# A two-layer decoder trunk: the first mixer fed with an x turned by the host, and the norm factor moved behind the projections

## The diff under test

The host lays out x turned (`x_turned_in`), all column parameters as one array (`columns`), the `gr` columns of both layers, and the whole operands of the convolution on TensorE (`shift_taps`). The first mixer's products are made of x times the norm weight without the norm factor; x and the first unit are loaded and split in quarters. The factor, from the squares of x as rows, is applied where the products leave PSUM: per token as a scale of ScalarE's copies (V, G), and for the units with channels on partitions by a product with the factor spread over all partitions (`rb`) on VectorE (gr, CB, CA, Q, K). The spreading runs in the middle of CB0, the gate logits run in the middle of Q. VectorE's building of the six convolution operands goes, and so do the transposes of parameters and taps and GpSimd's loads of taps. The core of the diff:

```diff
@@ SyncE: loads
-            for t in range(TT):
-                sp.dma_start(X[:, t, :], x[0, P * t:P * (t + 1), :]).then_inc(x_ready[t], 16)
                 if n == 0:
-                    sp.dma_start(dst[:, 0:k // 2], src[:, 0:k // 2]).then_inc(first_half_raw, 16)
-                    sp.dma_start(dst[:, k // 2:], src[:, k // 2:]).then_inc(raw_ready[0], 16)
+                    for q in range(4):
+                        ks = slice(2 * q, 2 * q + 2)
+                        if q % 2:
+                            sp.dma_start(xt[:, ks, :], x_turned_in[:, ks, :]).then_inc(xt_ready[q], 16)
+                        sp.dma_start(dst[:, ks], src[:, ks]).then_inc((part_raw[0:3] + [raw_ready[0]])[q], 16)
...
+                    if l == 0 and j == 2:
+                        for t in range(TT):
+                            sp.dma_start(X[:, t, :], x[0, P * t:P * (t + 1), :]).then_inc(x_ready[t], 16)
+                        load_gate_up(0)
+                    if l == 0 and j == 3:
+                        sp.dma_start(shift_w[:].rearrange("p q b v j -> p (q b v j)"), shift_taps[0, 0]).then_inc(shift_w_ready[0], 16)
@@ ScalarE: beginning
-            square(0, 0)
...
+            for q in range(4):
+                act.wait_ge(xt_ready[q], 16)
+                for k in (2 * q, 2 * q + 1):
+                    ins = act.activation(t_hi[:, k, :], xt[:, k, :], ACT.Copy, scale=ln1_cols[:, k:k + 1])
+                ins.then_inc(t_hi_ready, 1)
+                act.wait_ge((part_raw[0:3] + [raw_ready[0]])[q], 16)
+                part = slice(UNIT // 4 * q, UNIT // 4 * (q + 1))
+                act.activation(w_hi[:, hi_slot(0), part], raw[0][:, part], ACT.Copy).then_inc([part_hi, hi_ready][q // 3], 1)
...
             hi(2)
+            for t in range(TT):
+                act.wait_ge(x_ready[t], 16)
+                square(0, t, acc[:].rearrange("p c t -> p (c t)"))
             mixer(0)
@@ VectorE: beginning
-            normalize(0, 0)
-            normalize(0, 1)
...
+            for q in range(4):
+                dve.wait_ge(t_hi_ready, q + 1)
+                for k in (2 * q, 2 * q + 1):
+                    ins = dve.scalar_tensor_tensor(out=t_lo[:, k, :], in0=xt[:, k, :], scalar=ln1_cols[:, k:k + 1], in1=t_hi[:, k, :].bitcast(F32),
+                                                   op0=ALU.mult, op1=ALU.subtract)
+                ins.then_inc(t_lo_ready, 1)
+                part = slice(UNIT // 4 * q, UNIT // 4 * (q + 1))
+                dve.wait_ge([part_hi, hi_ready][q // 3], (q + 1, 1)[q // 3])
+                dve.tensor_tensor(w_lo[:, 0, part], raw[0][:, part], w_hi[:, hi_slot(0), part].bitcast(F32),
+                                  ALU.subtract).then_inc([part_lo, lo_ready][q // 3], 1)
@@ VectorE: first mixer
+                def scale_cb(g):
+                    after_unit(number_of(l, f"CB{g}"))
+                    if g:
+                        dve.wait_ge(cu_ready, g)
+                    dve.tensor_tensor(cgate, in_bank(f"CB{g}").rearrange("p (c t) -> p c t", c=2), by_rstd(), ALU.mult).then_inc(gate_step, 1)
+                def scale_qk(name):
+                    after_unit(number_of(l, name))
+                    dve.scalar_tensor_tensor(out=qk[:, "KQ".index(name)], in0=in_bank(name).rearrange("p (k t) -> p k t", k=KT),
+                                             scalar=DK ** -0.5 if name == "Q" else 1.0, in1=by_rstd(), op0=ALU.mult, op1=ALU.mult).then_inc(qk_ready, 1)
                 def conv_input(g):
                     dve.wait_ge(cgate_ready, 2 * l + g + 1)
+                    if l == 0:
+                        dve.tensor_tensor(cgate, cgate, by_rstd(), ALU.mult).then_inc(gate_step, 1)
...
+                    lo(b + 2)
+                    for t in range(TT):
+                        dve.wait_ge(rooted, t + 1)
+                        dve.reciprocal(rstd[:, t:t + 1], rstd[:, t:t + 1]).then_inc(inverted, 1)
+                    dve.wait_ge(rb_step, 1)
+                    dve.tensor_copy(rb[:], YB[:, 0, T:2 * T]).then_inc(rb_step, 1)
+                    dve.wait_ge(gr_done, 1)
+                    dve.tensor_tensor(gr_t, YB[0:2 * RANK, 0, 0:T], rb[0:2 * RANK, :], ALU.mult).then_inc(gr_copied, 1)
+                    lo(b + 3)
...
                 ins.then_inc(cum_ready, 1)
                 if l == 0:
-                    lo(b + 3)
+                    scale_cb(0)
+                    lo(b + 4)
                 differences(0)
                 differences(1)
                 if l == 0:
-                    lo(b + 4)
-                    shifted_taps()
                     conv_input(0)
                     lo(b + 5)
+                    scale_qk("Q")
                     conv(6)
                     lo(b + 6)
                     conv(7)
+                    scale_qk("K")
                     decayed(0)
                     decayed(1)
...
                     lo(b + 7)
-                    conv_weights(0, 0)
...
-                    conv(12)
+                    conv(10)
+                    scale_cb(1)
+                    conv(2)
                     conv_input(1)
...
-                    conv_weights(0, 1)
-                    conv_weights(0, 2)
@@ TensorE: first mixer
-                channels("CA0", between=gate_logits)
-                channels("CB0")
...
+                if l == 0:
+                    channels("CA0")
+                    channels("CB0", between=spread_rstd)
+                    channels("Q", between=gate_logits)
                 channels("K")
```

More of the change, by code:

```diff
@@ L124, in trunk @@
         w_lo = sb("w_lo", [P, RAW, UNIT], F32R)
+        s_xt = ExitStack()
+        on(s_xt)("beside_xt", [P, (RING - 1 - MOE0) % RING, UNIT])
+        xt = on(s_xt)("xt", [P, KD, T])
+        s_xt.close()
         w_hi = sb("w_hi", [P, RING, UNIT], F32R)
@@ L251, in trunk @@
         x_ready = [sem(f"x_ready{t}") for t in range(TT)]
-        first_lnw_ready, first_lnw_turned, first_lnw_columns, first_lnw_spread = (sem(s) for s in (
-            "first_lnw_ready", "first_lnw_turned", "first_lnw_columns", "first_lnw_spread"))
-        rows_ready, lnw_ready = sem("rows_ready"), sem("lnw_ready")
+        cols_ready, rb_step = sem("cols_ready"), sem("rb_step")
+        xt_ready = [sem(f"xt_ready{q}") for q in range(4)]
+        part_raw = [sem(f"part_raw{q}") for q in range(4)]
+        lnw_ready = sem("lnw_ready")
         gr_ready, small_ready = sem("gr_ready"), sem("small_ready")
         hi_ready, lo_ready, unit_used = sem("hi_ready"), sem("lo_ready"), sem("unit_used")
-        first_half_hi, first_half_lo = sem("first_half_hi"), sem("first_half_lo")
-        pool_step, consts_ready, turned_rows, params_ready = sem("pool_step"), sem("consts_ready"), sem("turned_rows"), sem("params_ready")
+        part_hi, part_lo = sem("part_hi"), sem("part_lo")
+        pool_step, consts_ready = sem("pool_step"), sem("consts_ready")
         small_hi, small_lo, router_ready = sem("small_hi"), sem("small_lo"), sem("router_ready")
@@ L387, in _, with load_shift, load_gate_up @@
         def _(sp):
[L388 to L392, removed]
-            for t in range(TT):
-                sp.dma_start(X[:, t, :], x[0, P * t:P * (t + 1), :]).then_inc(x_ready[t], 16)
+            def load_shift(l, i):
+                if i:
+                    sp.wait_ge(unit_used, used(number_of(l, "G1")))
+                    sp.dma_start(t_mem[:, :, HEADS * T:(HEADS + CT) * T], shift_taps[l, 1:3].rearrange("i p c -> p i c")).then_inc(shift_w_ready[1], 16)
+                else:
+                    sp.wait_ge(conv_grouped, GROUPS_BEFORE[l])
+                    sp.dma_start(shift_w[:].rearrange("p q b v j -> p (q b v j)"), shift_taps[l, 0]).then_inc(shift_w_ready[0], 16)
+            def load_gate_up(l):
+                if l:
+                    sp.wait_ge(logit_done, l)
+                for part in range(2):
+                    sp.dma_start(wgu[RANK * part:RANK * (part + 1)], w_gate_up[l]).then_inc(small_ready, 16)
             def load(n, src, k):
@@ L412, in load_mixer @@
                     if l == 0 and j == 0:
[L413 to L420, removed]
+                        sp.dma_start(gr_raw[:], gr_in).then_inc(gr_ready, 16)
+                    if l == 0 and j == 2:
[4 more added lines that the diff above has]
+                        sp.dma_start(shift_w[:].rearrange("p q b v j -> p (q b v j)"), shift_taps[0, 0]).then_inc(shift_w_ready[0], 16)
                 for i, j in enumerate([0, 1, 2, 3]):
@@ L439, in load_expert @@
                     sp.wait_ge(unit_used, item * N_FF + (MOE0 + u - RAW + 1))
+                    if isinstance(item, int) and item == 0 and MOE0 + u == number_of(1, "G1") + RAW:
+                        load_shift(1, 1)
                     if what == "down":
@@ L486, in _ @@
             step(pool.memset(ones[:], 1.0))
[L488 to L496, removed]
             step(pool.memset(mask_f[:], 0.0))
@@ L664, in v_half @@
                 def v_half(g):
+                    if l == 0:
```

(159 more changed lines are left out.)

167 lines of the change are left out of this document (71 added, 96 removed).

## The program it belongs to

```python
def rmsnorm(x, w):
    return x * lax.rsqrt(jnp.mean(x * x, axis=-1, keepdims=True) + EPS) * w

for l in range(2):                                    # x: 256 tokens x 1024, fp32
    h = rmsnorm(x, ln1_w[l])
    z = h @ w_in[l]                                   # columns: q, k (256 each), v, g (512 each), gr (16), ca, cb (512 each)
    gate_logit = gr @ w_gate_up[l] + b_gate[l]        # log_a = log_sigmoid(gate_logit) / 16
    o = gla(q * DK**-0.5, k, v, log_a)                # gated linear attention, 4 heads
    o = rmsnorm(o, gla_norm_w[l]) * silu(g)
    u = causal_dwconv(ca * sigmoid(cb), conv_w[l]) + conv_b[l]     # 31 taps, 512 channels
    u = silu(layernorm(u, cn_w[l], cn_b[l]))
    x = x + concat([o, u]) @ w_out[l]
    h = rmsnorm(x, ln2_w[l])
    x = x + (swiglu(h) if l == 0 else moe_top2_of_8(h))
out = rmsnorm(x, final_norm_w)
```

## Baseline

| | |
|---|---|
| time, median of 3 runs | 1192.56 us (1192.36 to 1192.6) |
| span of the profiled execution | 1190.8 us |
| its busy shares | PE 99%, DVE 83%, ACT 66%, POOL 8% |
| chain of work that ended last | PE 98%, DVE 1% |
| granted TensorE clock in every stretch | 1.00 |
| first x tile (0.5 MB) landed | 0.80 + 3.77 us |
| first product of V0 | 11.10 us |
| DMA in the first two fortieths of the span | 283 and 353 GB/s |
| VectorE busy in 28 to 60 us | 31.9 of 32 us |

### Its profile

One profiled execution on the slowest core, in us unless ns is written; L12 is line 12 of the kernel. 1 busy time (PEld: TensorE's weight loads), 2 busy tenths in 40 slices (PEclk: granted clock), 3 DMA queues, 4 the chain that ended last, 5 costly groups with the idle time before them and its releaser, 6 DMA issues.

```text
span 1190.8 us, 15679 instructions
## 1 busy us (share of the span) xinstructions
PE 1178.0 (99%) x6216; PEld 992.2 (83%) x6216; DVE 990.2 (83%) x915; ACT 784.0 (66%) x693; POOL 94.2 (8%) x160
## 2 busy tenths in 40 slices
PE   9999999999999999999999999999999999999996
PEld 8987888888898788888888888888888888888885
DVE  5988767556668898899799889879879889979997
ACT  6766544434655667677677677768658668667764
POOL 8230000000123000000000000000000000000000
PEclk9999999999999999999999999999999999999999
DMA  9972665656556279999999999999999999999990
GB/s 283 353 228 71 205 202 179 196 191 181 206 183 209 73 266 369 388 373 379 390 373 394 377 370 395 377 380 388 379 376 391 383 384 378 381 386 377 396 338 38
DMA packets 184999, 362.72 MB, mean 305 GB/s; under 512 B 10568, under 2 KB 70746, under 8 KB 184922
## 3 DMA queue, kind: packets, MB, share of 16 engines
q1 hardware_dynamic: 178170, 343.22, 80.4%
q0 software_dynamic: 6736, 18.43, 4.4%
q10 hardware_dynamic: 16, 0.00, 0.0%
HBM read 350.64 MB, written 7.86 MB: 301 GB/s over the span
## 4 chain that ended last, share of the span: by engine, by line
PE 98%; DVE 1%; DMA 0%; ACT 0%; issue 0%; DVEq 0%; ACTq 0%
PE YB L2294 18%; PE WBS L2273 14%; PE WBS L2275 13%; PE WBS L2274 13%; PE YB L1882 6%; PE WBS L1788 6%; PE WBS L1791 3%; PE YB L1863 3%; PE WBS L1998 2%; PE YB L2285 2%; PE YB L2309 2%; PE WBS L1778 2%; PE WBS L1779 1%; PE WBS L1780 1%; PE YB L2061 1%; PE WBS L1843 1%
## 5 line engine op out<-in xcount | busy, mean ns | idle before, releaser
L1020 DVE TENSOR_TENSOR w_lo<-raw,w_hi 128x2048 fp32r<-128x2048 f32 x319 | 716.9, 2286 | 78.3 <-ACT w_hi L617 77.3
L617 ACT ACTIVATE w_hi<-raw 128x2048 fp32r<-128x2048 f32 x324 | 597.8, 1915 | 6.7 <-DMA raw<-in_w_in 6.6
L2273 PE MATMUL WBS<-w_hi,t_both 128*128 128x512 f32 x704 | 278.0, 395 | 0.0
L2275 PE MATMUL WBS<-w_hi,t_both 128*128 128x512 f32 x704 | 274.7, 390 | 0.0
L2274 PE MATMUL WBS<-w_lo,t_both 128*128 128x512 f32 x704 | 274.2, 389 | 0.0
L2275 PEld LDWEIGHTS WBS<-w_hi,t_both 128*128 128x128 f32 x704 | 132.2, 188 | 28.2
L2274 PEld LDWEIGHTS WBS<-w_lo,t_both 128*128 128x128 f32 x704 | 132.3, 188 | 26.5
L2273 PEld LDWEIGHTS WBS<-w_hi,t_both 128*128 128x128 f32 x704 | 132.2, 188 | 26.2
L971 ACT ACTIVATE eT_hi<-YB 128x512 fp32r<-128x512 f32 (+1 forms) x48 | 27.1, 564 | 143.6 <-PE YB L2309 143.6
L2294 PE MATMUL YB<-w_hi,eT_hi 128*128 128x512 f32 x320 | 99.3, 391 | 0.0
L2294 PE MATMUL YB<-w_lo,eT_hi 128*128 128x512 f32 x320 | 98.7, 390 | 0.0
(11 more groups left out here) (330 smaller groups left out, 1459.2 us busy)
## 6 DMA issues: line engine op xcount, KB each, us to landing
raw<-in_we_down SPq DMA_DIRECT2D x88, 1024.0 KB, 7.1
raw<-in_we_gate SPq DMA_DIRECT2D x80, 1024.0 KB, 6.9
raw<-in_we_up SPq DMA_DIRECT2D x80, 1024.0 KB, 6.9
raw<-in_w_in SPq DMA_DIRECT2D x19, 1024.0 KB, 5.6
raw<-in_wd_gate SPq DMA_DIRECT2D x11, 1024.0 KB, 5.3
raw<-in_wd_up SPq DMA_DIRECT2D x11, 1024.0 KB, 5.5
raw<-in_wd_down SPq DMA_DIRECT2D x11, 1024.0 KB, 5.0
raw<-in_w_out SPq DMA_DIRECT2D x8, 1024.0 KB, 13.2
```

Of the source, the lines that this page charges most:

```text
L617: act.activation(w_hi[:, hi_slot(n, item), :], raw[slot][:], ACT.Copy).then_inc(hi_ready, 1)
L1020: dve.tensor_tensor(w_lo[:, slot], raw[slot][:], w_hi[:, hi_slot(n, item), :].bitcast(F32), ALU.subtract).then_inc(lo_ready, 1)
L2273: pe.matmul(bank, xs_hi[:, k0 + k, :], hi[:, k, :], start=start, stop=False)
L2275: ins = pe.matmul(bank, xs_lo[:, k0 + k, :], hi[:, k, :], start=False, stop=stop)
```

## Forecast, written ahead of the run

TensorE, without real pause from 11.1 us, was taken to bound the kernel, its first-mixer loss or gain moving the end. 5 us won at the start and in turns, 9 to 10 lost to waits: 1196.8 us, range 1189.5 to 1199.8.

## On the chip

Slower: a run takes 1.1% more time than it did.

| | before | after |
|---|---|---|
| time, median | 1192.58 us (1192.36 to 1192.64) | 1205.79 us (1205.5 to 1206.62) |
| ratio, 95% interval | | 1.0112 (1.010 to 1.0125) |
| span of the profiled execution | 1190.8 us | 1204.9 us |
| chain of work that ended last | PE 98%, DVE 1% | PE 93%, DVE 4%, DMA 1% |
| first product of V0 | 11.10 us | 9.74 us |

The change made the kernel 13.2 us slower. In the profiled executions 11.7 us are lost before the first mixer's output projection, nearly nothing between it and the experts (11.8 us there), and 2.8 us more in the experts, whose code was not touched. The two spans differ by 14.1 us and not by 13.2, since the profiled execution after is the longest of its four (1206.62 us).

What follows compares the result with a forecast made beforehand.

Steps and rivals of the forecast that it cites:

- The change makes the kernel slower, because K and the levels will wait for VectorE's list behind the later logits: First mixer: logits at 29.9 us instead of 22.6 delay VectorE's fixed order, so K and level 0 wait; slower had 0.67.
- TensorE was to stand still for over 5 us ahead of K: First mixer: TensorE ends Q near 34 us, K can start only near 39.5, so over 5 us idle.
- level 0 was to start near 53 us: First attention level: start near 53 us instead of 50.01, 3 us lost.
- from CA0 to the logits 14.8 us were counted: First mixer: logits, moved to the middle of Q, start 14.8 us after CA0's 15, given as 29.9 us.
- VectorE's list from the end of the scans to the second decayed pair: First mixer: 16.8 us before; a split (2.3) and a tap copy leave, four scalings (0.6 each) join.
- Up to level 5 about 2 us more were to be lost, less 1.2 us saved: Levels up to 5: two more scalings and CB1's conv input cost about 2 us; one conv operand saves 1.2.
- CA0 starts near 15 us instead of 19.54; 4.5 us are won: Kernel start: squares, normalisation and turning go; last quarter lands near 9 us, CA0 starts near 15, 4.5 us won.
- an end near 12 us and 1.45 us a quarter: Kernel start: VectorE's share of splitting x, estimated at 1.45 us a quarter, ends near 12 us.
- 5 us won, 9 to 10 lost, some 4 us slower: Whole-kernel sum: 5 us won at the start and in turns, about 9 to 10 lost to waits; forecast 1196.8 us.
- No later idle time would give a delay back: After the first mixer: no idle time found that returns a delay, so the end moves by TensorE's loss or gain there.
- Otherwise the 4.5 us stay won and the time is 1187.5 us: Rival: VectorE's list is shorter, K and levels do not wait, removed transposes stay won: 1187.5 us; faster had 0.20.

## Review

### Why the prediction was wrong in its size

The main cause of the 13.2 us is the place of the gate logits. They moved from the middle of the unit CA0 to the middle of Q, since they now wait for the norm factor that is spread in the middle of CB0. They ran at 34.78 instead of 22.60 us, and with them VectorE's list of scans, splits, convolution and level operands, which has no gap, moved back by 12 us (the scans from 28.33 to 40.15 us); TensorE stood still for 5.47 us ahead of K's unit, and the first attention level began 8.2 us later. With the logits alone put back into CA0, without the norm factor on them, and with the copy of the spread factor and the split of Q's unit put behind the scans, the kernel took 1195.63 us instead of 1205.79, 10.2 us less. The rest is some 2.7 us in the experts, from tiles that moved by 192 bytes per partition: with only their addresses restored the kernel took 1203.06 us. With both put back it took 1192.47 us beside 1192.63 of the kernel before.

**The change makes the kernel slower, because K and the levels will wait for VectorE's list behind the later logits.** Right in direction and in mechanism. TensorE was to stand still for over 5 us ahead of K and did so for 5.47; K was to start near 39.5 us and started at 44.44; level 0 was to start near 53 us and started at 58.18. Each place is about 5 us late, 4.5 of them by one error, the next point. The rest is small: from CA0 to the logits 14.8 us were counted (and 15 + 14.8 written as 29.9), and it took 15.3; VectorE's list from the end of the scans to the second decayed pair comes out of the forecast's terms at some 16.5 us and took 17.1. Up to level 5 about 2 us more were to be lost, less 1.2 us saved, and 1.7 were.

**CA0 starts near 15 us instead of 19.54; 4.5 us are won.** This step failed. CA0 started at 19.47 us, 0.07 us earlier than before. Of the 4.5 us missing, 1.9 are a late VectorE, 2.05 the clock, and 0.5 TensorE's products behind the last split, which at the full clock took 3.5 us where 3 were counted. VectorE began its splits of the quarters at 8.11 us, where an end near 12 us and 1.45 us a quarter imply 6.2, and ended them at 13.9; its share per quarter was as estimated (1.43 us). It began late because the first quarter of x was there for ScalarE only at 7.17 us; in the kernel before the first half megabyte, a whole tile of x, had landed at 4.57 us. The first quarter was one of eight pieces, and it was issued at 1.28 us behind the load of the column parameters, where the tile before had been issued first, at 0.80 us; which of these made it late was not tried. The Trainium skill, in "Perfetto Trace Analysis", section "DMA Optimizations", says that splitting transfers may let some of the work start sooner; no run here shows the splitting by itself: V0's first product did come at 9.74 instead of 11.10 us, but the normalising and turning of x ahead of it were gone too, and the first data came later.

The other part is the clock. TensorE did its warm-up products, whose results are not read, up to 5.8 us, stood idle for 4 us, and ran V0 at 0.21 us a product up to 14.1 us instead of 0.12. The clock column of that trace shows 1.00 there, but with the tiles of the experts at their old addresses, a run in which V0 was just as slow, it shows 0.50 from 10 to 14 us. With the loop of warm-up products made longer (a count of 22 instead of 8) the idle time was gone and CA0 started at 17.42 us. The Trainium skill, in "TensorE: Matmul & The Clock Gate", section "What's actually happening", has the array at 1.2 GHz when idle or cold and at 2.4 when busy; the trace agrees in the granted clock of 0.50 from 46 to 48 us, behind K's wait, with the same 0.21 us a product.

**5 us won, 9 to 10 lost, some 4 us slower.** The losses were priced as waits at the full clock. Behind K's wait the clock fell as well, but VectorE's list set the pace there: it had the first operands of level 0 ready only at 58.03 us, when TensorE had just begun the last product ahead of that level (57.73). Behind level 5's wait of 1.46 us the low clock did cost time, and the products of the G units there took 7.26 us; with K's unit split earlier, where the clock stayed full, they took 5.67. That is 1.6 us, and the late load of the convolution operands adds 0.5. With the 4.5 us that the start did not win these make up most of the difference between the 4.2 us forecast and the 11.7 us that the first mixer lost.

**No later idle time would give a delay back.** Right for idle time: the delay is 11.7 us at the first mixer's output projection and 11.8 us at the first expert product. But nothing in the forecast looked at what a change of constants does to work that it does not touch, and the experts became 2.8 us longer in the profiled executions, without any idle time.

**Otherwise the 4.5 us stay won and the time is 1187.5 us.** Not so, and a run shows how little of the start could have come through: even with the logits early, the addresses restored and V0 at the full clock, where CA0 started at 17.23 us, 1.8 us earlier than without the longer warm-up, only 1.1 us came through (1191.35 us against 1192.47). Level 5 waits there for VectorE's list, which came only 1.0 us earlier.

### What to carry to other kernels

When an operation moves, follow what its in-order consumers have queued behind it: here four small products moved by 12 us, and the whole of another engine's list moved with them, although both engines had idle time. Waits behind one late list do not add up, so taking one away only shows the next (5.5 us removed at K gave 2.4 us by level 5); move the head of the list instead. After a change of constant or scratch tiles, compare the mean duration of the products in stages that were not touched, and restore their addresses before anything else is explained.

### What was not expected of the hardware

- The same products with nothing waiting took about 1% longer a pair (0.458 against 0.454 us) when the tiles they read were 192 bytes per partition higher, and were back at 391, 390 and 389 ns by the modelled means with the old addresses; this is worth 2.7 us of 1205. From the first to the last expert product it is 748.3 to 748.4 us in the four kernels with the old addresses and 751.1 to 751.3 us in the four with the shifted ones.
- A wait of 1.46 us, ahead of level 5, was followed by the low clock (0.50 granted from 83 to 86 us, and 7.26 us for the G products behind the level); a wait of 1.47 us at the same place, with K's unit split earlier, was not (1.00 granted, and 5.67 us). The length of a wait alone did not tell whether the clock fell.
